# A decoder layer on 8 cores: loads issued ahead of the first barrier, and another order of VectorE's and GpSimd's work in the key stage

### Which function is being tuned?

```python
mod = c @ w_ada + b_ada                       # adaLN vector; sh1, sc1 are its first 2,048 columns
h = rms_norm(x, norm1_g) * (1.0 + sc1) + sh1
proj = h @ w_in                               # u, q | kc, vc, ksl, vsl, kw, vw | gates
k_cmp = rms_norm(compress_blocks(kv4(kc), *cmp_k), kc_gain)   # block MLP: gelu(flat @ w1 + b1) @ w2 + b2
v_cmp = compress_blocks(kv4(vc), *cmp_v)
k_sel = rms_norm(kv4(ksl), ks_gain)
k_win = rms_norm(kv4(kw), kw_gain)            # ksl, vsl, kw, vw: 128 columns each
```

### What does the change do?

Stage_prep gets four buffers for the pieces of w_ada in place of three (two of them, and the raw weights wkv, in memory that the keys take later); the fourth piece is issued with no wait. When the first piece has been used, SyncE's queue issues x tiles 0 to 3, and when the fourth has landed GpSimd's queue issues the weights of the compression MLP (W1c, W2c, posT); both were issued behind the barrier. TensorE no longer waits for all constants. In the key stage VectorE sums the squares of tile s (dve_ss) before it normalises x of tile s + 3, and not after it; the three moves of transposed keys go to three successive steps; GpSimd stores the values of a group one step after its fourth tile, and the keys in a place of their own. Some semaphores are merged.

```diff
@@ -244,6 +244,11 @@
...
+                m.W1c = [sb("W1c%d" % kv, [128, 32, 256], BF16, st) for kv in range(2)]
+                m.W2c = sb("W2c", [128, 2, 2, 64], BF16, st)
+                m.posT = sb("posT", [64, 2, 32], BF16, st)
+                m.d_x = [sem("kv_d_x%d" % j) for j in range(4)]
+                m.d_w1 = sem("kv_d_w1")
                 with ExitStack() as st2:
                     stage_prep(nc, m, st2, sb, sem)
                 nc.all_engine_barrier()
@@ -295,29 +300,34 @@
...
-    wst = [m.early.rearrange("p (k n) -> p k n", k=8)] + [sb("wst%d" % j, [128, 8, 512], F32, st)[:] for j in (1, 2)]
-    wkv = sb("wkv", [128, 8, 768], F32, st)
+    kt0, kt1 = m.KT[0][:].bitcast(F32), m.KT[1][:].bitcast(F32)
+    wst = [m.early, kt0[:, 0:4096], kt0[:, 4096:8192], sb("wst3", [128, 4096], F32, st)[:]]
+    wst = [w.rearrange("p (k n) -> p k n", k=8) for w in wst]
+    wkv = kt1[:, 0:6144].rearrange("p (k n) -> p k n", k=8)
...
-        e.dma_start(out=cols[:, 0:8], in_=m.ccol_d[:, :]).then_inc(d_const, 16)
+        e.dma_start(out=cols[:, 0:8], in_=m.ccol_d[:, :]).then_inc(d_cond, 16)
         for n in range(4):
             if n == 3:
-                e.dma_start(out=wkv[:], in_=m.w_in[:, 1024:1792].rearrange("(k p) n -> p k n", p=128)).then_inc(d_wkv, 16)
-                e.wait_ge(p_mod, 1)
-            e.dma_start(out=wst[n % 3], in_=wada_v[:, :, n * 512:(n + 1) * 512]).then_inc(d_wst[n], 16)
+                e.dma_start(out=wkv, in_=m.w_in[:, 1024:1792].rearrange("(k p) n -> p k n", p=128)).then_inc(d_wkv, 16)
+            e.dma_start(out=wst[n], in_=wada_v[:, :, n * 512:(n + 1) * 512]).then_inc(d_wst[n], 16)
...
+        e.wait_ge(p_mod, 1)
+        for s in range(4):
+            e.dma_start(out=m.early[:, s * D:(s + 1) * D], in_=m.xr[s * 128:(s + 1) * 128, :]).then_inc(m.d_x[s], 16)
...
+        e.wait_ge(d_wst[3], 16)
+        for kv in range(2):
+            for h in range(2):
+                e.dma_start(out=m.W1c[kv][h * 64:(h + 1) * 64], in_=m.w1_d[kv][:, :, :]).then_inc(m.d_w1, 16)
+        e.dma_start(out=m.W2c[:], in_=m.w2_d[:, :, :, :]).then_inc(m.d_w1, 16)
+        e.dma_start(out=m.posT[:], in_=m.pos_d[:, :, :]).then_inc(m.d_w1, 16)
...
     def pe(e):
-        e.wait_ge(d_const, 96)
+        e.wait_ge(d_cond, 16)
...
 
     def dve(e):
-        e.wait_ge(d_const, 96)
+        e.wait_ge(d_cond, 16)
+        e.wait_ge(d_const, 80)
...
         for s in range(NT + 6):
             if 0 <= s - NX < NT:
                 sp_turn(e, s - NX)
-            if s < NT:
+            if NX <= s < NT:
                 e.dma_start(out=xs[s % NX], in_=m.xr[s * 128:(s + 1) * 128, :]).then_inc(d_x[s % NX], 16)
...
-    def dve_k(e, s):
-        b, n = banks[4 + s % 2], 2 if window(s) else 1
+    def dve_ss(e, s):
+        n = 2 if window(s) else 1
         t = kst[s % 2]
         e.wait_ge(a_ks, s + 1)
         if s >= 2:
             e.wait_ge(a_kr, s - 1)
         e.tensor_reduce(out=t[:, 0, 0:2 * n], in_=sq[:, 0:n, :].rearrange("p a (h d) -> p (a h) d", d=64), axis=AX.X, op=ALU.add).then_inc(v_kss, 1)
+
+    def dve_kn(e, s):
+        b, n = banks[4 + s % 2], 2 if window(s) else 1
+        t = kst[s % 2]
         e.wait_ge(a_kr, s + 1)
         if s >= 2:
...
-    def dve_kt(e, q):
+    def dve_kt(e, q, part):
+
         e.wait_ge(p_kt, 4 * q + 4)
-        for g in range(2):
+        if part < 2:
+            g = part
             r = slice(g * 64, (g + 1) * 64)
             e.tensor_scalar(out=m.KT[g][r, q * 512:(q + 1) * 512], in0=kt_banks(q)[0][r, :], scalar1=cols[r, 40:41], scalar2=None,
                             op0=ALU.mult).then_inc(v_kt, 1)
+            return
         if q >= 2:
             e.wait_ge(d_kw[q % 2], 16 * (q // 2))
         n = 128 * n_win(q)
-        if q % 2 == 0 and cmp_done(4, 4 * q + 5):
-            e.wait_ge(a_kc, cmp_done(4, 4 * q + 5))
+        if q % 2 == 0 and cmp_done(4, 4 * q + 7):
+            e.wait_ge(a_kc, cmp_done(4, 4 * q + 7))
         e.tensor_scalar(out=kwst[q % 2][:, 0:n], in0=kt_banks(q)[1][:, 0:n], scalar1=cols[:, 41:42], scalar2=None, op0=ALU.mult).then_inc(v_kt, 1)
...
@@ -773,28 +794,25 @@
         for s in range(3):
             dve_x(e, s)
         for s in range(STEPS):
+            if s < NT:
+                dve_ss(e, s)
             if s + 3 < NT:
                 dve_x(e, s + 3)
             if s < NT:
-                dve_k(e, s)
+                dve_kn(e, s)
             if s == 17:
                 e.wait_ge(p_pos, 1)
                 e.tensor_tensor(out=cols[:, 57:61], in0=banks[2][:, 0:4], in1=cols[:, 48:52], op=ALU.add).then_inc(v_pos, 1)
             c = cmp_at(s)
             if c:
                 dve_cmp(e, c[0], c[1])
-            if s % 4 == 1 and 0 <= (s - 5) // 4 < NG:
-                dve_kt(e, (s - 5) // 4)
+            if s % 4 and 0 <= (s - 5) // 4 < NG:
+                dve_kt(e, (s - 5) // 4, s % 4 - 1)
             if s % 4 == 0 and 1 <= s // 4 <= NG:
                 dve_c(e, s // 4 - 1)
...
     def pool(e):
-        for kv in range(2):
-            for h in range(2):
-                e.dma_start(out=W1c[kv][h * 64:(h + 1) * 64], in_=m.w1_d[kv][:, :, :]).then_inc(d_w1, 16)
...
         for s in range(STEPS):
-            if s % 4 == 1 and 0 <= (s - 5) // 4 < NG:
+            if s % 4 == 3 and 0 <= (s - 5) // 4 < NG:
                 q = (s - 5) // 4
                 n = n_win(q)
                 e.wait_ge(v_kt, 3 * q + 3)
                 e.dma_start(out=m.kw_scr[4 * q:4 * q + n, :, :].rearrange("s p t -> p s t"),
                             in_=kwst[q % 2][:, 0:n * 128].rearrange("p (s t) -> p s t", t=128)).then_inc(d_kw[q % 2], 16)
+            if s % 4 == 0 and 1 <= s // 4 <= NG:
+                q = s // 4 - 1
+                n = n_win(q)
                 e.wait_ge(a_v, 4 * q + 4)
                 e.dma_start(out=m.vw_scr[4 * q:4 * q + n, :, :].rearrange("s p d -> p s d"),
                             in_=vwst[q % 2][:, 0:n, :, :].rearrange("p s g d -> p s (g d)")).then_inc(d_vw[q % 2], 16)
```

More of the change, by code:

```diff
@@ L303, in stage_prep @@
     d_const, d_wst, d_wkv = sem("pr_d_const"), [sem("pr_d_wst%d" % j) for j in range(4)], sem("pr_d_wkv")
+    d_cond = sem("pr_d_cond")
     g_set, p_mod, v_mod = sem("pr_g_set"), sem("pr_p_mod"), sem("pr_v_mod")
-    p_modc, v_modc, v_col, v_sh = sem("pr_p_modc"), sem("pr_v_modc"), sem("pr_v_col"), sem("pr_v_sh")
-    p_b, v_b, p_bc = sem("pr_p_b"), sem("pr_v_b"), sem("pr_p_bc")
+    v_sh = sem("pr_v_sh")
+    p_b, v_b = sem("pr_p_b"), sem("pr_v_b")
     def sp(e):
-        e.dma_start(out=cols[:, 0:8], in_=m.ccol_d[:, :]).then_inc(d_const, 16)
+        e.dma_start(out=cols[:, 0:8], in_=m.ccol_d[:, :]).then_inc(d_cond, 16)
         for n in range(4):
             if n == 3:
-                e.dma_start(out=wkv[:], in_=m.w_in[:, 1024:1792].rearrange("(k p) n -> p k n", p=128)).then_inc(d_wkv, 16)
-                e.wait_ge(p_mod, 1)
-            e.dma_start(out=wst[n % 3], in_=wada_v[:, :, n * 512:(n + 1) * 512]).then_inc(d_wst[n], 16)
+                e.dma_start(out=wkv, in_=m.w_in[:, 1024:1792].rearrange("(k p) n -> p k n", p=128)).then_inc(d_wkv, 16)
+            e.dma_start(out=wst[n], in_=wada_v[:, :, n * 512:(n + 1) * 512]).then_inc(d_wst[n], 16)
             if n == 0:
@@ L334, in pe @@
             for k in range(8):
-                mm = e.matmul(banks[n][0:1, :], lhsT=cols[:, k:k + 1], rhs=wst[n % 3][:, k, :], start=(k == 0), stop=(k == 7))
+                mm = e.matmul(banks[n][0:1, :], lhsT=cols[:, k:k + 1], rhs=wst[n][:, k, :], start=(k == 0), stop=(k == 7))
             mm.then_inc(p_mod, 1)
@@ L339, in pe @@
             mm = e.matmul(banks[4][:, j:j + 1], lhsT=modrow[0:1, j * 128:(j + 1) * 128], rhs=ones[0:1, 0:1], start=True, stop=True)
-        mm.then_inc(p_modc, 1)
+        mm.then_inc(p_mod, 1)
         e.wait_ge(v_sh, 2)
@@ L351, in pe @@
             mm = e.matmul(banks[7][:, j:j + 1], lhsT=brow[0:1, j * 128:(j + 1) * 128], rhs=ones[0:1, 0:1], start=True, stop=True)
-        mm.then_inc(p_bc, 1)
+        mm.then_inc(p_b, 1)
     def dve(e):
-        e.wait_ge(d_const, 96)
+        e.wait_ge(d_cond, 16)
+        e.wait_ge(d_const, 80)
         e.tensor_copy(out=m.identb[:], in_=m.ident[:])
@@ L361, in dve @@
                             op=ALU.add).then_inc(v_mod, 1)
-        e.wait_ge(p_modc, 1)
-        e.tensor_copy(out=modcol[:, 0:16], in_=banks[4][:, 0:16]).then_inc(v_modc, 1)
-        e.wait_ge(v_modc, 1)
+        e.wait_ge(p_mod, 5)
+        e.tensor_copy(out=modcol[:, 0:16], in_=banks[4][:, 0:16]).then_inc(v_mod, 1)
+        e.wait_ge(v_mod, 5)
         e.scalar_tensor_tensor(out=cols[:, 24:32], in0=modcol[:, 8:16], scalar=1.0, in1=cols[:, 8:16], op0=ALU.add,
-                               op1=ALU.mult).then_inc(v_col, 1)
+                               op1=ALU.mult).then_inc(v_mod, 1)
         e.wait_ge(g_set, 2)
@@ L369, in dve @@
             e.tensor_copy(out=sh33[:, :, j], in_=modcol[:, 0:8]).then_inc(v_sh, 1)
-        e.wait_ge(v_col, 1)
+        e.wait_ge(v_mod, 6)
```

(28 more changed lines are left out.)

### What did one profiled run look like?

The page is one execution under the profiler, slowest core; times in us unless marked ns, Lnnn a source line. Parts: engine busy times, 40 slices in busy tenths (PEclk is TensorE's granted clock), DMA queues, the critical chain, the costliest instruction groups (busy, mean ns, idle before and its releaser), DMA issues. The chain is left out here.

```text
span 2982.1 us, 46381 instructions; the slowest of 8 cores (2949.5 to 2982.1 us)
## 1 busy us (share of the span) xinstructions
PE 2527.0 (85%) x13652; PEld 1125.8 (38%) x13652; DVE 1267.9 (43%) x2820; ACT 1705.3 (57%) x2499; POOL 165.8 (6%) x168
## 2 busy tenths in 40 slices
PE   6388888886588389999999999999887687999998
PEld 2144344444254134343443443444333243333333
DVE  1255555553577341221312322333345444665665
ACT  0355555554012379999999999999887322111111
POOL 0100000001010100000000000000000010121110
PEclk8688888888688699999999999999999799999999
DMA  5999889993675210101001000000003061121202
GB/s 156 193 197 183 178 185 185 188 185 77 195 220 141 45 27 1 27 1 27 18 8 25 16 8 23 21 21 19 18 16 103 11 184 38 43 66 48 57 1 114
DMA packets 284612, 243.72 MB, mean 82 GB/s; under 512 B 208498, under 2 KB 241778, under 8 KB 284051
## 3 DMA queue, kind: packets, MB, share of 16 engines
q1 hardware_dynamic: 266420, 197.60, 28.7%
q0 software_dynamic: 17952, 43.15, 6.2%
HBM read 194.34 MB, written 25.45 MB: 74 GB/s over the span
## 5 line engine op out<-in xcount | busy, mean ns | idle before, releaser
L1720 ACT ACTIVATE PT<-bk 128x1024 bf16<-128x1024 f32 x1168 | 1137.5, 1024 | 150.3 <-PE bk L1588 93.0
L1588 PE MATMUL bk<-MQ,KTx 128*128 128x512 bf16 x2176 | 652.8, 380 | 24.9 <-DVE MQ L1815 16.1
L1607 PE MATMUL bk<-PT,Vreg 128*128 128x512 bf16 x2176 | 642.0, 379 | 12.4 <-DVE osb L1758 10.2
L514 PE MATMUL bk<-Wkv,xT 128*128 128x512 bf16 (+1 forms) x1024 | 249.6, 397 | 119.1 <-DMA xT<-xn 64.5
L1607 PEld LDWEIGHTS bk<-PT,Vreg 128*128 128x128 bf16 x2176 | 207.9, 97 | 283.5 <-issue 43.5
L2023 ACT ACTIVATE rst<-bk 128x512 f32<-128x512 f32 x128 | 76.3, 597 | 408.9 <-PE bk L1972 380.7
L1588 PEld LDWEIGHTS bk<-MQ,KTx 128*128 128x128 bf16 x2176 | 163.0, 97 | 259.9 <-issue 208.8
L1987 PE MATMUL bk<-W2b,hid 128*128 128x512 bf16 x1024 | 241.7, 378 | 21.3 <-DVE KTx L2093 18.7
L1774 DVE TENSOR_SCALAR rsc<-bk 128x1 f32<-128x1 f32 x128 | 20.0, 156 | 546.2 <-PE bk L1630 546.1
L2093 DVE TENSOR_TENSOR KTx<-bk,KTx 128x512 f32<-128x512 f32 x256 | 176.1, 691 | 81.1 <-PE bk L1987 63.4
L514 PEld LDWEIGHTS bk<-Wkv,xT 128*128 128x128 bf16 x1024 | 106.7, 110 | 227.9 <-issue 172.6
(11 more groups left out here) (214 smaller groups left out, 2785.6 us busy)
## 6 DMA issues: line engine op xcount, KB each, us to landing
Woutb<-xr SPq DMA_DIRECT2D x128, 512.0 KB, 5.3
wring<-w_ada POOLq DMA_DIRECT2D x16, 1024.0 KB, 8.0
Vreg<-w_ff SPq DMA_DIRECT2D x32, 512.0 KB, 3.4
KTx<-xr SPq DMA_DIRECT2D x16, 512.0 KB, 6.0
out<-KTx SPq DMA_DIRECT2D x16, 512.0 KB, 2.7
Woutb<-w_ada SPq DMA_DIRECT2D x2, 2048.0 KB, 15.4
wst<-w_ada SPq DMA_DIRECT2D x2, 2048.0 KB, 19.1
xt_scr<-xT SPq DMA_DIRECT2D x16, 256.0 KB, 5.2
```

What stands on the lines that cost most here:

```text
L514: e.matmul(o, lhsT=xT[q % 2][:, k, c0:c0 + 128], rhs=m.Wkv[:, k, 256:256 + n], start=(k == 0), stop=False)
L1588: mm = e.matmul(o, lhsT=lk, rhs=MQ[p][g][:, s_ // 16, :], start=True, stop=(mk is None))
L1607: mm = e.matmul(OB[g], lhsT=lv, rhs=PT[n % NPT][:, g * 512:(g + 1) * 512], start=(idx == 0), stop=(idx == nb - 1))
L1720: e.activation(out=PT[n % NPT][:], in_=SC[n % 2][:], func=AF.Exp).then_inc(a_e, 1)
```

### What were the times without the change?

| | us |
|---|---|
| median of 3 executions (2976.91 to 3055.27) | 2987.85 |
| the profiled execution's own time | 2983.12 |
| its span on the slowest core, core 6 | 2982.1 |
| spans of the 8 cores | 2949.5 to 2982.1 |
| PE (TensorE) busy in the span | 2527.0 (85%) |
| ACT (ScalarE) busy in the span | 1705.3 (57%) |
| DVE (VectorE) busy in the span | 1267.9 (43%) |

### Faster or slower?

Faster: a run takes 0.95% less time than it did.

| us | before | after |
|---|---|---|
| median | 2989.86 (2976.91 to 3055.27, 6 runs) | 2955.3 (2950.33 to 3029.97, 6 runs) |
| ratio to before, 95% interval | 1 | 0.9905 [0.988, 0.993] |
| profiled execution, own time / span of its slowest core | 2983.12 / 2982.1 (core 6) | 2950.33 / 2949.3 (core 0) |
| span, mean of 8 cores | 2963.6 | 2937.3 |
| first projection of the key stage, mean of 8 cores | 112.0 | 85.5 |

The kernel is about 1% faster. The medians take in some slower executions of both kernels and the ratio does not, so it is not the quotient of the medians. The mean span shrinks by 26.3 us, and the first projection comes 26.5 us earlier. The stretch of 128 tiles after it is only 1.8 us shorter, and what follows it takes 2 us more.

A forecast was written before the change was run, and what follows sets the result against it. The prediction took the key stage's start to be bound by DMA engines carrying weights, its steady part by TensorE with small stalls. 28 + 15 = 43 us off 2987.85 gave about 2945 us, range 2915 to 2972 us.

The forecast's parts named there:

- the likeliest verdict (within 2%): Whole kernel: time within 2% of before, chance 0.80; faster by over 2% had 0.18, slower by over 2% 0.02.
- 28 us at the start: Start of the key stage: with the compression weights loaded earlier, first projection at 88 us, not 116.25 us; 28 us gained.
- 15 us in the steady part: Steady part of the key stage: 15 us net off the 53.5 us that TensorE waits for kn.
- the first stage would hardly shorten (0 to 2 us): First stage, before the barrier: shorter by only 0 to 2 us, as its loads fill the DMA engines.
- the 21.2 us that the prediction used: Steady part: ScalarE's wait for the values' store, upstream of kn; the earlier store takes most of it away.
- what xn inside that chain adds: Steady part: xn between the sums and the reciprocal lengthens kn's chain by up to 0.3 to 0.5 us.
- the way to the other side: Steady part: fewer stalls keep the granted clock higher, giving 45 us or more; 2915 us, over 2% faster, chance 0.18.

### Why was the prediction right at the start and wrong in the steady part?

Predicted were 2945 us, 43 us less than before; measured were 2955.3 us, a ratio of 0.9905 [0.988, 0.993], about 28 us less. The range 2915 to 2972 us held it, and the likeliest verdict (within 2%) came. Of the two terms of the sum, 28 us at the start and 15 us in the steady part, the first came and the second did not; the total stayed in the range because the range was 57 us wide.

**The main cause of the gain is that the weights of the compression MLP no longer cross the barrier together with the first tiles.** The prediction put the first projection at 88 us instead of 116 us and gained 28 us by it. Measured on the same footing, the mean of 8 cores, it moved from 112.0 to 85.5 us, 26.5 us, and the mean span shrank by 26.3 us. So nearly all of the gain lies ahead of the first projection. With the weights alone put back behind the barrier the first projection came at 107.0 us and the ratio was 0.9989 [0.9962, 1.0015], though the four x tiles were still early. With the early loads alone, and VectorE's and GpSimd's work in the old order, the first projection came at 84.0 us, and the ratio was 0.9943 [0.9908, 0.9978]. So the diagnosis was right: DMA engines busy with the weights held up the first transpose, and the four x tiles, early instead of late, gave only 5 us of it (112.0 against 107.0 us).

The Trainium skill, "DMA: Bandwidth & Descriptors", section "Queues, rings and completion order", says that each DMA engine takes turns between the queues that have work for it, packet by packet. By that, a transpose on SyncE's queue shares every engine with weights on GpSimd's queue, whichever was issued first. The traces agree: with the weights put back behind the barrier, 143 of their packets (16 KB, 1.6 us each) and 175 of the first transpose's (256 bytes) ran between 88 and 103 us (core 0), about one for one. TensorE could start on that tile at 108.30 us, 25.7 us after the transpose was issued; with the weights early it started 4.1 us after (82.47 to 86.52 us). All the weights together hold the 16 engines for 26 us, which is the size of the gain.

**That the first stage would hardly shorten (0 to 2 us)** held at its lower end: its last VectorE copy began at 74.9 us before and at 75.5 us after in the mean of 8 cores, though the fourth piece of w_ada was issued with no wait; it landed only at 46.7 us (core 0).

**The step that failed is the second term: "Net I take 15 us of the 53.5".** It stood for fewer waits of TensorE for kn, the normalised keys of two tiles earlier, which free its PSUM bank. The stretch of the 128 projections shrank by 1.8 us, from 594.0 to 592.2 us, which is within the scatter of single executions. The waits for kn did fall, and by more than was forecast: from 53.9 to 10.6 us in the mean of 8 cores. But the waits for xT, the transposed tile, grew from 23.5 to 50.9 us, and a wait of 31.9 us appeared for kwst, the third of the moves of transposed keys, which now comes two steps later and frees a bank that the compression MLP writes. TensorE's waits summed to 104.3 us after 100.1 us. The earlier store did take ScalarE's waits for it away, but they were 9.5 us in the mean of 8 cores; the 21.2 us that the prediction used are the highest of the eight. The prediction counted what the new order takes off kn's chain and what xn inside that chain adds (0.3 to 0.5 us; in fact the chain from sq to kn got 0.2 us shorter). It did not count what the order does to xn itself. With the sums first, VectorE reaches xn of tile s + 3 only when tile s has been projected and squared; it starts 0.62 us after the sums instead of 1.57 us before them, its lead over its own projection falls from 12.60 to 11.56 us (core 0), the transpose and the next load of x start later, and ScalarE's waits for x grow from 16.5 to 68.8 us.

Three runs support that. With xn put back ahead of the sums and all else of the change kept, the stretch took 578.1 us and the kernel 2931.72 us, ratio 0.985 [0.9821, 0.9878]: this part of the change cost about 14 us, as much as the rest of it gained in the key stage. With x tiles 4 to 127 not loaded, the same swap gained nothing (540.3 against 536.5 us), so the order costs time only beside the loads. With the three moves in one step again and the sums first, the stretch took 590.1 us: the wait for kwst went, and its time came back as waits for xT and kn. Spreading the moves thus paid nothing while the sums came first. From all in their old places (596.5 us) to moves spread, stores apart and xn first (578.1 us) it is 18 us; how this divides between the order of the stores, the moves and their meeting with xn was not run. Nor do the runs say whether the late transposes or the late loads of x cost the 14 us.

**That a higher granted clock could raise the gain** was named as the way to the other side, with 45 us or more. It did not come: the granted clock of the stretch was 0.86 of the full 2.4 GHz before and 0.87 after. It came partly with xn ahead of the sums: 0.89, and TensorE's busy time for the same matmuls fell from 487.7 to 478.2 us, 9.5 of the 14.1 us, while its waits fell by 5 us. Without the x loads it was 0.92 to 0.93 and 462 to 463 us. The Trainium skill, "TensorE: Matmul & The Clock Gate", Part 1, has activity release the throttle of TensorE; these runs agree in part: without the x loads, with 73 to 78 us of waits, the clock was 0.92 to 0.93, and with 98 to 104 us of waits 0.85 to 0.89. But within the second group neither the sum nor the number of the waits orders it: before, TensorE had 54 waits of 100.1 us in all and a clock of 0.86; with xn ahead of the sums it had 54 of 99.2 us and 0.89; with the sums first and the moves in one step 78 of 98.5 us and 0.85. So how the place of xn raises the clock, by which most of its 14 us come, is not shown.

Open: whether the 56 us that the x loads cost in the stretch are bandwidth (184 to 190 GB/s and 0.87 to 0.91 DMA share with them, 83 GB/s and 0.46 to 0.50 without) or time to landing (the median of a transpose falls from 4.5 to 3.1 us without them); no run separated the two.

### What carries over to other kernels?

Look at what is in flight on the DMA engines when a new stage issues its first transfers: a bulk load that is needed only later belongs under the stage before, here 26 us for a few moved lines. In a stage where transfers are slow, as here, try the instruction that feeds the next transfer ahead of a chain that ends on TensorE, even if the latter shows the most waits; here that order was worth 14 us. A wait that vanishes from the table is a gain only if the sum of the waits, or the length of the stretch, falls with it; measure these, and do the parts of a bundle alone, as one of them can eat what another earns.

### What did the hardware show that was not expected?

- While the weights (4 MB as they land) were in flight on GpSimd's queue, SyncE's queue was held not only by a transpose (13.49 us before) but, with the weights put back behind the barrier, by the issue of a plain load of 512 bytes broadcast to 128 rows (13.29 us, against 0.43 us with the weights early). The transpose issued 2 us ahead of that load held the queue for 1.45 us only, and landed late all the same: the time that an issue holds its queue does not say which transfer is slow.
- Beside packets of 16 KB and 1.6 us on another queue, a transpose of 256 KB in packets of 256 bytes advanced by about one packet for each large one: 19.6 us from its first packet to its 1,024th (88.1 to 107.7 us), against 1.4 us with the weights out of the way.
- The same matmuls of the key stage were busy for 492.5 us at a granted clock of 0.86 (before), 478.2 us at 0.89 (xn ahead of the sums) and 462 us at 0.93 (no x loads, xn ahead). The first two have the same sum of waits, so a table of waits does not show this part of the cost.
